# First value gathers, sums and weights of a product-key expert layer placed earlier; two choices and a decay scan placed later

### What is the reference?

```python
proj = x @ w_in                      # q, k, v, r, decay, u, v and gate columns of both mixers
m  = sigmoid(g_a) * (y_a @ w_br_a) + sigmoid(g_b) * (y_b @ w_br_b)
x1 = LN(alpha * x + m @ w_o)
# channel mixer, for blocks of 128 tokens
q  = normalised (x1 @ w_q)           # 8 heads x 2 halves x 128
s1, i1 = top_k(q[half 0] . keys, 16);  s2, i2 = top_k(q[half 1] . keys, 16)
sc, ci = top_k(s1[:, None] + s2[None, :], 16)
idx    = i1[ci // 16] * 128 + i2[ci % 16]
w      = softmax(sc) * gelu(u_tab[idx] . x1)
y      = sum over heads and choices of w * v_tab[idx]
x2 = LN(alpha * x1 + y);  x3 = x2 + (p @ w_pe) * sigmoid(x2 @ w_pg)
```

### What was edited?

The first couple's 16 value gathers are issued in other slots: eight in step 0, six in step 1, two in step 2 (before: twelve in step 1, four in step 2). Its four groups of sums stand in slots 3, 6, 10 and 15 of step 1 (before: 7, 11, 15 and slot 3 of step 2), and the activation, weights and spread of step 1 stand two slots or one earlier. The choices of steps 3 and 4 start 11 and 6 slots later. In the second group's mixers q and k are computed first, and the low-rank decay, its logarithm and its scan come among the v columns. The two memsets of `wpadV` go from VectorE to GpSimd.

```diff
--- before.py
+++ after.py
@@ -39,6 +39,9 @@
 UB, VB = 6, 8
 LAG = 4
 LATE, END = 15, ITERS - 1
+FIRST_SUMS = {(1, 3): 0, (1, 6): 4, (1, 10): 8, (1, 15): 12}
+FIRST_V = {(0, k + 2): k for k in range(VB)} | {(1, k + 1): k for k in range(VB, 12)} | {(1, k + 2): k for k in (12, 13)} | {
+    (2, k - 14): k for k in (14, 15)}
 X2_OF_FIRST = 2 * PH
 PAIR = 2 * TOPK
 SAMPLE_ROUTES_AT = 19
@@ -96,10 +99,14 @@
 
     j0, j1 = TILES[g][:2]
     q = columns(g, "q")
-    out = [("job", g, "low", 0)] + q[:2] + [("job", g, "decay", h) for h in range(H)] + [("soft", g)] + q[2:]
-    out += [("scan", g)] + columns(g, "k")
+    low, decay = [("job", g, "low", 0)], [("job", g, "decay", h) for h in range(H)]
     v = [natural(g, "v", i) for i in range(4)]
-    out += v[0] + [("decays", j0)] + v[1] + [("decays", j1)] + v[2] + ([("decays", NT)] if g else []) + v[3]
+    if g:
+        out = q + columns(g, "k") + low + v[0] + decay + [("soft", g)] + v[1] + [("scan", g)] + v[2] + [("decays", j0)]
+        out += v[3] + [("decays", j1), ("decays", NT)]
+    else:
+        out = low + q[:2] + decay + [("soft", g)] + q[2:] + [("scan", g)] + columns(g, "k")
+        out += v[0] + [("decays", j0)] + v[1] + [("decays", j1)] + v[2] + v[3]
     r = columns(g, "r")
     att, o, kv, ot = ({j: [("job", g, name, i, j) for i in range(2)] for j in TILES[g]} for name in ("att", "o", "kv", "ot"))
     out += [att[j0][0], r[0], o[j0][0], kv[j0][0], att[j0][1], r[1], r[2], o[j0][1], kv[j0][1], att[j1][0], r[3], r[4],
@@ -195,6 +202,10 @@
             put(choice(0, 1)[6:], -1, (1, 3, 5))
         elif r == 2:
             put(choice(0, 2), -1, (9, 10, 11, 12, 13, 14, 16, 18, 20))
+        elif r == 3:
+            put(choice(0, 3), 0, (11, 12, 13, 14, 17, 19, 20, 22, 24))
+        elif r == 4:
+            put(choice(0, 4), 1, (6, 8, 10, 12, 14, 15, 17, 19, 21))
         elif r == 2 * PH:
             put(choice(*divmod(r, PH)), r - 3, (7, 9, 11, 13, 15, 16, 17, 19, 21))
         else:
@@ -235,7 +246,6 @@
             behind.setdefault((at, k + 2), []).append(e)
             if e[2] == "pe":
                 behind.setdefault((at, k + 4), []).append(("take", e))
-    behind.setdefault((1, 0), []).append(("clear",))
     for part, e in enumerate(x1[1]):
         behind[-1, 6 + 2 * part] = [e] + behind.get((-1, 6 + 2 * part), [])
     choices = choices_at()
@@ -259,14 +269,14 @@
                 out.append(("x2", n // PH - 1, k // 2 - 2))
             if n == X2_OF_FIRST and k in (9, 11):
                 out.append(("x2", 0, k // 2 - 4))
-            if n in range(ITERS) and k == 1:
+            if n in range(ITERS) and k == (0 if n == 1 else 1):
                 out.append(("gelu", n))
-            if n in range(ITERS) and k == 3:
+            if n in range(ITERS) and k == (1 if n == 1 else 3):
                 out.append(("weights", n))
                 if n % 2:
                     out.append(("spread", n // 2))
-            d = TOPK * (n - 1) + k - 3 - LAG
-            if d % 4 == 0 and d in range(ITERS * TOPK):
+            d = FIRST_SUMS.get((n, k), TOPK * (n - 1) + k - 3 - LAG)
+            if d % 4 == 0 and d in range(ITERS * TOPK) and (d >= TOPK or (n, k) in FIRST_SUMS):
                 out.append(("sums", *divmod(d, TOPK)))
             b = (TOPK * (n - SAMPLE_DOTS_AT) + k + 1) // 2
             if k % 2 and b in range(S):
@@ -522,6 +532,7 @@
         pj_done, pj_act, pj_dve = sem("pj_done"), sem("pj_act"), sem("pj_dve")
         soft_part, mid_ok, fac_ok, ent_ok, e_ok, qk_ok = (sem(n) for n in (
             "soft_part", "mid_ok", "fac_ok", "ent_ok", "e_ok", "qk_ok"))
+        clear_ok = sem("clear_ok")
         att_ok, s_ok, ms_ok, sdo_ok, on_ok, kpad_ok, qpad_ok, s0_new = (sem(n) for n in (
             "att_ok", "s_ok", "ms_ok", "sdo_ok", "on_ok", "kpad_ok", "qpad_ok", "s0_new"))
         var_ok, sd_ok, vn_ok, m_ok, x1_ok, x2_ok = (sem(n) for n in ("var_ok", "sd_ok", "vn_ok", "m_ok", "x1_ok", "x2_ok"))
@@ -706,8 +717,12 @@
                     v_in[slot], 16)
 
             for n in range(-1, ITERS + 2):
+                if n == 0:
+                    pool.wait_ge(pj_done, JOB["job", 0, "wo", 3, 1] + 1)
                 if n == 1:
-                    pool.wait_ge(pj_done, JOB["job", 0, "wo", 3, 1] + 1)
+                    pool.wait_ge(pj_done, JOB["job", 0, "wq", 1, 1] + 1)
+                    for pad in wpadV:
+                        pool.memset(pad, 0.0).then_inc(clear_ok, 1)
                 if n + 1 < ITERS:
                     pool.wait_ge(route_ok, ROUTE[divmod(n + 1, PH)] + 1)
                 if n == SAMPLE_DOTS_AT:
@@ -720,8 +735,9 @@
                         gather_u(u_sample(k // 2), idxT[:, FIRST + k // 2:FIRST + k // 2 + 1])
                     if n + 1 < ITERS:
                         gather_u(u_number(n + 1, k), idx[:, (n + 1) % AHEAD, k:k + 1])
-                    m, i = divmod(TOPK * (n - 1) + k - LAG, TOPK)
-                    if m not in range(ITERS):
+                    at_v = FIRST_V.get((n, k), TOPK * (n - 1) + k - LAG)
+                    m, i = divmod(at_v, TOPK)
+                    if m not in range(ITERS) or m == 0 and (n, k) not in FIRST_V:
                         continue
                     if i == 0:
                         pool.wait_ge(idxv_ok, m // 2 + 1)
@@ -875,7 +891,7 @@
                 act.wait_ge(w_ok, m + 1)
                 if m >= 2:
                     act.wait_ge(v_used, v_number(2 * m - 3, TOPK - 1) + 1)
-                act.wait_ge(ap_ok, 2)
+                act.wait_ge(clear_ok, 2)
                 for j in range(4):
                     b = slice(32 * j, 32 * j + 32)
                     dst = wpadV[m % 2].rearrange("p a b -> p (a b)").rearrange("p (c x) -> p c x", c=4)
@@ -1282,10 +1298,6 @@
                                         mask.unsqueeze(1).broadcast_to([128, 2, 128]), ALU.mult).then_inc(att_ok, 1)
                 elif what == "take":
                     combine(args[0])
-                elif what == "clear":
-                    v.wait_ge(pj_done, JOB["job", 0, "wq", 1, 1] + 1)
-                    v.memset(wpadV[0], 0.0)
-                    v.memset(wpadV[1], 0.0).then_inc(ap_ok, 1)
                 elif what == "scan":
                     scan(*args)
                     if args[0] == 0:
@@ -1355,10 +1367,10 @@
                         pe.wait_ge(pj_act, ACT_DONE[JOB_AT[n - BANKS]])
                     else:
                         pe.wait_ge(pj_dve, DVE_DONE[JOB_AT[n - BANKS]])
+                if e == ("job", 1, "q", 0, 0):
+                    pe.wait_ge(x2_in, 16)
                 if name == "low":
                     pe.wait_ge(gl_in, 16)
-                    if g:
-                        pe.wait_ge(x2_in, 16)
                     for k in range(KC):
                         if g == 0 and k % 2 == 0:
                             pe.wait_ge(x_in[k // 2], 16)
@@ -1531,7 +1543,7 @@
                 if first:
                     if j:
                         pe.wait_ge(y_read, j)
-                    pe.wait_ge(ap_ok, 2)
+                    pe.wait_ge(ap_ok, 1)
                     for s in range(2):
                         mm(Y[:, s, :], aP, x1[:, j, 512 * s:512 * s + 512], start=True, stop=False)
                 if d % PAIR == 0:
```

### What did one profiled run look like?

One profiled execution on the slowest core, in us unless ns is written; L12 is line 12 of the kernel. 1 busy time (PEld: TensorE's weight loads), 2 busy tenths in 40 slices (PEclk: granted clock), 3 DMA queues, 4 the chain that ended last, 5 costly groups with the idle time before them and its releaser, 6 DMA issues.

```text
span 2016.3 us, 19839 instructions
## 1 busy us (share of the span) xinstructions
PE 1438.4 (71%) x6728; PEld 893.8 (44%) x6728; DVE 1164.5 (58%) x2991; ACT 405.2 (20%) x829; POOL 990.6 (49%) x1052
## 2 busy tenths in 40 slices
PE   8999998988878888898948874354533335564556
PEld 7888877764644456565615531132301001230113
DVE  1110227776777756766785657666867666665521
ACT  2310202332322222321111221111211110211010
POOL 0000003356655555655665666656666666656662
PEclk9999999999978899999978985676856555586688
DMA  7336544899999999999998999989999999989993
GB/s 284 120 141 232 185 167 147 328 396 407 388 343 412 413 410 410 409 411 390 374 405 305 410 395 409 378 335 353 335 377 361 335 340 349 340 316 382 354 381 130
DMA packets 171889, 673.22 MB, mean 334 GB/s; under 512 B 19423, under 2 KB 22623, under 8 KB 157966
## 3 DMA queue, kind: packets, MB, share of 16 engines
q0 software_dynamic: 149760, 545.33, 70.7%
q1 hardware_dynamic: 22030, 126.63, 16.5%
HBM read 664.48 MB, written 7.41 MB: 333 GB/s over the span
## 4 chain that ended last, share of the span: by engine, by line
PE 35%; DVE 21%; issue 14%; POOL 10%; DMA 9%; another core or an unknown queue 8%; ACT 2%; SPq 0%; DVEq 0%; POOLq 0%; PEldq 0%; ACTq 0%
PE PJ L1497 15%; DVE at L1259 9%; POOL at L705 6%; DMA at<-in_v_tab,idxV 6%; PE PJ L1389 5%; POOL at L696 5%; PE PJ L1373 4%; PE Y L1547 4%; DMA at<-in_u_tab,idx 3%; PE PJ L1396 2%; DVE at L1187 1%; DVE at L1231 1%; DVE inds L1186 1%; DVE inds L1189 1%
## 5 line engine op out<-in xcount | busy, mean ns | idle before, releaser
L696 POOL DMA_INDIRECT at<-in_u_tab,idx x512 | 487.0, 951 | 621.4 <-DVEq L1242 321.5
L1259 DVE CUSTOM_DVE_ANT_0 at<-at,XD 128x1024 f32<-128x1024 f32 x512 | 612.3, 1215 | 164.9 <-DMA at<-in_u_tab,idx 110.6
L705 POOL DMA_INDIRECT at<-in_v_tab,idxV x512 | 487.0, 951 | 361.4 <-PE Y L1547 142.8
L1547 PE MATMUL Y<-at,at 128*32 128x512 f32 x2048 | 350.2, 788 | 337.4 <-DMA at<-in_v_tab,idxV 210.1
L1497 PE MATMUL PJ<-at,at 128*128 128x256 f32 (+1 forms) x1792 | 414.8, 391 | 17.8 <-DVE at L1109 5.8
L1497 PEld LDWEIGHTS PJ<-at,at 128*128 128x128 f32 x1792 | 342.3, 193 | 96.3 <-issue 24.9
L1547 PEld LDWEIGHTS Y<-at,at 128*32 128x32 f32 x2048 | 72.4, 130 | 537.2 <-issue 535.6
L1389 PE MATMUL PJ<-at,at 128*128 128x256 f32 (+2 forms) x960 | 228.6, 396 | 15.8 <-issue 8.8
L1389 PEld LDWEIGHTS PJ<-at,at 128*128 128x128 f32 (+2 forms) x960 | 171.4, 181 | 74.9 <-issue 24.8
L1373 PE MATMUL PJ<-at,at 128*128 128x256 f32 (+1 forms) x640 | 145.0, 385 | 1.0 <-issue 1.0
L1373 PEld LDWEIGHTS PJ<-at,at 128*128 128x128 f32 (+1 forms) x640 | 108.4, 171 | 40.3 <-issue 14.0
(11 more groups left out here) (213 smaller groups left out, 1308.0 us busy)
## 6 DMA issues: line engine op xcount, KB each, us to landing
at<-in_w_blk SPq DMA_DIRECT2D x72, 1024.0 KB
at<-in_w_q SPq DMA_DIRECT2D x16, 1024.0 KB, 6.0
at<-in_w_o SPq DMA_DIRECT2D x8, 1024.0 KB, 7.1
at<-in_u_tab,idx POOLq DMA_INDIRECT x512
at<-in_v_tab,idxV POOLq DMA_INDIRECT x512
at<-in_state SPq DMA_DIRECT2D x4, 1024.0 KB
out_st_s<-at SPq DMA_DIRECT2D x4, 1024.0 KB
at<-in_w_pg SPq DMA_DIRECT2D x2, 2048.0 KB
```

The source lines that it names most:

```text
L696: pool.indirect_dma_start(ubuf[slot], None, u_tab, bass.IndirectOffsetOnAxis(rows_of, 0)).then_inc(u_in[slot], 16)
L705: pool.indirect_dma_start(vbuf[slot], None, v_tab, bass.IndirectOffsetOnAxis(rows_of, 0)).then_inc(v_in[slot], 16)
L1259: v.tensor_tensor_reduce(out=t, in0=t, in1=XD[:, :], scale=1.0, scalar=0.0, op0=ALU.mult, op1=ALU.add, accum_out=hraw[:, n % 2, k:k + 1]). ...
L1547: last = mm(Y[32 * c:32 * c + 32, s, :], wpadV[d // PAIR % 2][:, g, :], vbuf[slot][:, 512 * s:512 * s + 512], start=False, stop=final)
```

### How long did it take before?

| | before |
|---|---|
| median of 3 runs, us | 2023.9 (2018.12 to 2024.83) |
| profiled execution, us | 2018.15 |
| its span, us | 2016.3 |
| busy: PE, DVE, GpSimd, ACT | 71%, 58%, 49%, 20% |
| read from HBM | 664.48 MB, 333 GB/s over the span |
| software queue (gathers) | 545.33 MB, 70.7% of 16 DMA engines' span |
| mean granted TensorE clock | 0.83 |

### What happened to the run time?

New time over old: 1.0065, so slower.

The changed kernel takes 2031.17 us (median of 14 runs, 2026.54 to 2042.3) against 2018.88 us for the kernel before in the same comparison (14 runs, 2013.16 to 2025.09). The ratio is 1.0065, with a 95% interval of [1.0045, 1.0084]: it is slower by 0.65%. The profiled execution took 2025.18 us, its span is 2023.4 us.

A forecast was written before the change was run, and what follows sets the result against it. It took TensorE, busy 45 of 50 us around 400 us, and DMA, full from 400 us, as limits. Some 6 us from two stops plus 2 to 4 us, less 1 to 2 us, gave 7 to 8 us: 2016 us, between 2005 and 2028.

The forecast's parts named there:

- eight of them in step 0 take 10.2 us of transfer off the full stretch: Eight value gathers, 1.28 us each at 411 GB/s, move to step 0, out of the full DMA stretch from 400 us.
- 4.6 MB of room before 400 us: From 350 to 400 us the DMA has about 93 GB/s free, room for nearly nine gathers of 0.524 MB.
- a head start there should last to the end: Gathers run in the same order from step 2 on and DMA stays full at 700 us, so the lead lasts.
- a gain of 2 to 4 us: Less waiting for transfers in the full stretch following the removed TensorE stops: perhaps 2 to 4 us more.
- 1 to 2 us for new stops: Taken off the gain for new stops at the sums, which now follow the weights more closely.
- the scan and the memsets: About 5.7 us of decay scan and two memsets on VectorE, ahead of TensorE's 3.67 us stop, are now elsewhere.
- two stops of TensorE: Removing TensorE's stops of 3.67 us before a query turn and 2.24 us before a group of sums gives some 6 us.
- The other side: Choices crowd step 1 on VectorE, sums hold TensorE's queue, second mixers slip some 8 us: 2032 us; slower by over 0.3%: 0.14.

### Why was the prediction wrong?

The prediction said 2016 us, 7 to 8 us faster; the kernel takes 2031.17 us against 2018.88, a ratio of 1.0065.

The main cause is the early issue of the eight value gathers (rows of `v_tab`, which TensorE sums). On the kernel before, this move alone gives a ratio of 1.0083 [1.0055, 1.0111]; with gathers and sums in their old slots the rest of the change gives 0.9964 [0.9934, 0.9994].

**The step that failed: "eight of them in step 0 take 10.2 us of transfer off the full stretch", since they fit into 4.6 MB of room before 400 us and "a head start there should last to the end".** The sum entered this step as a gain of 2 to 4 us; made alone, the move cost 0.83%, some 17 us (11 to 22 by the interval). Three things were wrong in it.

- The room was an average over 50 us. From 350 to 400 us the changed kernel moved 357 GB/s against 318, 1.95 MB more, less than half of the 4.2 MB of eight gathers. Key gathers (rows of `u_tab`, which VectorE's dot products read) came late in exchange: one that left GpSimd at 387.0 us in the changed kernel and at 386.8 us in the old one was used after 18.2 us in place of 9.1, and VectorE waited 14.4 us in place of 2.8. The Trainium skill, page "DMA: Bandwidth & Descriptors", section "Two DMAs through the same engine are not ordered", says that within one queue of one engine descriptors start in order. The trace agrees: all gathers share the one software queue of the profile, and the key gather issued behind the eight value gathers was used 9.1 us later than without them.
- The place that the eight gathers left stayed empty. There are eight value buffers, and the first sums that free them start at 431.72 us in the changed kernel and at 431.82 us before, though they were placed four slots earlier: in TensorE's order they stand behind the transpose of a choice's queries (its query turn), which the late dot products held up by 11.02 us, where the prediction had taken off 1 to 2 us for new stops. So between 385.73 and 433.90 us GpSimd issued no value gather, where the old kernel issued eight from 405.44 us on. Inside this gap it stood 9.46 us for VectorE to free a key buffer, while VectorE waited 7.13 us for an activation on ScalarE that TensorE's stop had made late. The old kernel had a stop of 9.34 us there too, but with three value gathers issued just ahead of it. In 420 to 436 us the DMA ran at a share of 0.73 and 268 GB/s; the old kernel had 0.93 and 362 GB/s, and the changed one with gathers and sums put back 1.03 and 411 GB/s.
- The gain was counted in the stretch that got more transfers and not in the one that lost them. Over 350 to 500 us the changed kernel moved 351 GB/s against 374; the missing 3.45 MB are 8.4 us at 411 GB/s. The first value gather of step 2 was issued 7.3 us later than before, and that of step 8 8.2 us later: the head start had become a lag, and the lag lasted.

How the loss is shared between late key gathers and the gap is not settled. With four early gathers VectorE waited just 4.5 us for key gathers, and with the eight put behind most key gathers just 4.3 us, yet these took 1.0036 and 1.0058 times the old time. So late key gathers alone do not explain it. A DMA share of 0.63 to 0.82 from 420 to 436 us is in all the traces with early gathers, against 0.93 to 1.03 without them. With four early gathers the first value gather of step 2 came 10.3 us late in the trace, no less than in the traces with eight issued from step 0's third slot on (7.3 to 10.5 us), so the loss is not shown to grow with their number. A version with more value buffers, and slots in which GpSimd would fill them during the gap, was not tried; neither were the early sums alone.

**Borne out in direction: the scan and the memsets.** The prediction put some 6 us on two stops of TensorE, one of them the 3.67 us before the queries of choice 4, behind 5.7 us of scan and memsets on VectorE. With choices, gathers and sums all put back, that stop is gone from the trace (the turn starts at 427.76 us without one), and the rest of the change took 0.9969 [0.9942, 0.9996] of the old time, about 6 us less (1 to 12 by the interval). The medians are only 2.7 us apart, so the size is not certain. That it comes from the scan and memsets and not from the early weights or the mixers' order was not separated.

**The other side: a time that came close by luck, for another reason.** As its strongest way to a slower kernel the prediction named crowded choices, sums that wait for weights, and 2032 us, some 8 us above its base of 2023.9 us. The kernel took 2031.17 us, but from a base of 2018.88 us: the loss was 12.3 us. And the choices are not the main cause: with the gathers in their old slots, late and early choices gave 0.9964 and 0.9969. With early gathers, putting the choices back changed the ratio from 1.0065 to 1.0035, with intervals that overlap, and moved TensorE's stop from a query turn (11.02 us) to the first sums, which then did wait for their weights (8.10 us).

### What carries over to other kernels?

Moving a load earlier occupies its buffer earlier and leaves its old place empty: unless the consumer that frees the buffer also runs earlier, so that a later load can move up, the transfer is only exchanged for a gap later on. Look for the releaser of the next load into that buffer, and for a stop of the issuing engine that the moved loads used to cover, before counting a gain. Count bytes over the whole stretch up to where both versions run in the same order again, and look at room in a DMA in slices as short as the consumers' slack.

### What did the runs show of the hardware that was not expected?

After the stop of 11.02 us TensorE's granted clock is 0.58 in the mean of 404 to 420 us, so part of that stretch is at the lower of its two levels (1.2 GHz): the first 16 matmuls of the projection after it took 5.79 us, where 16 of them take 3.6 us at the full clock (64 in 14.40 us just before the stop). This stop thus cost some 2 us more than its own length.

Issue on GpSimd has a price of its own in these runs: each gather takes 0.94 us with 0.30 us before it, 1.24 us, close to the 1.28 us that its 0.524 MB need at 411 GB/s. By this estimate gathers issued without a pause just about fill the DMA, and after a stop for buffers GpSimd has little to catch up with; in the traces the lag of 7.3 us at step 2 was still 8.2 us at step 8.
